# Context gate-up: the product of a tile behind the rows of the next turn, and half a head of rows moved from down to gate-up

## The diff under test

In the gate-up VectorE does half a head of rows first; the product of a tile then stands behind the half head that belonged to the next tile. The gate-up takes 5.5 heads of rows, and GpSimd fetches eight rows further there. The down projection takes the second half of that head first and has five halves in place of six. The number of heads entered per block in the bookkeeping is as before.

```diff
+    AHEAD = TOPK // 2
...
-            fetching(block, experts, heads)
+            fetching(block, experts, heads, AHEAD)
...
             @block.vector
             def _(dve):
-                def tile(t, j, turn):
-                    split_ahead(dve=dve, tile=(t, j, turn))
-                    if not isinstance(t, int):
-
-                        experts.use(dve, 0, 8 * j, 8 * j + 8, turn)
+                def product(t, j):
 
                     dve.wait_ge(act_ready.sem, act_ready.at(1) + t)
                     dve.tensor_tensor(hff[0][:, bass.ds(t * 512, 512)], silu[:, j, :],
                                       ps[:, j, 512:1024], ALU.mult).then_inc(unit_free[j].sem, 1)
-                with_last(11, dve, tile)
+
+                experts.use(dve, 0, 0, AHEAD)
+                with dve.Fori(0, heads - 1) as i:
+                    experts.use(dve, 0, AHEAD, TOPK, i)
+                    product(i * 2, 0)
+                    experts.use(dve, 1, 0, AHEAD, i)
+                    product(i * 2 + 1, 1)
+                experts.use(dve, heads - 1, AHEAD, TOPK)
+                product(8, 0)
+                experts.use(dve, heads, 0, AHEAD)
+                product(9, 1)
+                product(10, 0)
...
                 for t in range(DOWN_TILES):
-                    if t // 2 < heads:
-                        experts.use(dve, t // 2, 8 * (t % 2), 8 * (t % 2) + 8)
+                    head, half = divmod(t + 1, 2)
+                    if head < heads:
+                        experts.use(dve, head, AHEAD * half, AHEAD * half + AHEAD)
...
-                    product_wait(dve, t)
                     if t < 4:
                         continue
+                    product_wait(dve, t)
```

## The program it belongs to

```python
def peer_ffn(h, ...):            # per token: 8 heads x 16 chosen experts
    u = peer_u[ib]               # gathered rows of 1024
    act = gelu(einsum('btd,bthkd->bthk', hb, u))
    return einsum('bthk,bthkd->btd', gb * act, peer_v[ib])

def swiglu(h, w_gu, w_down):     # D_MODEL 1024, D_FF 2816
    gu = h @ w_gu
    return (silu(gu[..., :D_FF]) * gu[..., D_FF:]) @ w_down
```

## Baseline

| | before |
|---|---|
| time, median of 3 runs | 3455.86 us (3451.96 to 3457.59) |
| profiled execution | 3450.59 us, span 3448.8 us |
| PE busy | 2914.2 us (84%) |
| DVE busy | 2372.6 us (69%) |
| ACT busy | 1095.2 us (32%) |
| POOL busy | 967.5 us (28%) |
| DMA | 1034.12 MB, mean 300 GB/s |
| product (L2677) | 33 times, about 0.69 us each |

### Its profile

The page is one execution under the profiler, slowest core; times in us unless marked ns, Lnnn a source line. Parts: engine busy times, 40 slices in busy tenths (PEclk is TensorE's granted clock), DMA queues, the critical chain, the costliest instruction groups (busy, mean ns, idle before and its releaser), DMA issues. The chain is left out here.

```text
span 3448.8 us, 40030 instructions
## 1 busy us (share of the span) xinstructions
PE 2914.2 (84%) x14726; PEld 2169.6 (63%) x14726; DVE 2372.6 (69%) x3812; ACT 1095.2 (32%) x1623; POOL 967.5 (28%) x1028
## 2 busy tenths in 40 slices
PE   8899679948599879898599525777999999999999
PEld 7587268437386328695387212222788887887787
DVE  4657966687777666758876886565665675757665
ACT  3444110011100114443200101111554565656663
POOL 0000154565554560000344667777000000000000
PEclk9999689969799999999699858999999999999999
DMA  7765999999999994757999999999455455553253
GB/s 294 281 222 201 422 392 422 415 411 420 386 406 413 399 403 159 270 187 283 406 409 411 411 400 420 420 402 418 160 191 163 157 185 171 183 172 124 86 190 127
DMA packets 224549, 1034.12 MB, mean 300 GB/s; under 512 B 28816, under 2 KB 31376, under 8 KB 166288
## 3 DMA queue, kind: packets, MB, share of 16 engines
q1 hardware_dynamic: 76944, 495.19, 39.1%
q0 software_dynamic: 147456, 536.94, 38.7%
HBM read 1030.98 MB, written 1.05 MB: 299 GB/s over the span
## 5 line engine op out<-in xcount | busy, mean ns | idle before, releaser
L350 DVE TENSOR_TENSOR w_lo<-raw,w_hi 128x1024 fp32r<-128x1024 f32 (+1 forms) x460 | 547.4, 1205 | 419.5 <-ACT w_hi L337 418.6
L2168 POOL DMA_INDIRECT arena_layer<-in_peer_u,arena_layer x512 | 482.0, 941 | 1179.4 <-DVE arena_layer L2078 726.0
L2234 DVE CUSTOM_DVE_ANT_0 arena_layer<-arena_layer,ps 128x1024 f32<-128x1024 f32 x512 | 604.8, 1219 | 156.7 <-DMA arena_layer<-in_peer_u,arena_layer 124.9
L337 ACT ACTIVATE w_hi<-raw 128x1024 fp32r<-128x1024 f32 (+1 forms) x460 | 476.6, 1043 | 562.2 <-PE ps L740 382.2
L2230 DVE SCALAR_TENSOR_TENSOR ps<-arena_layer,ps 128x1024 f32<-128x1024 f32 x336 | 433.1, 1289 | 232.0 <-DMA arena_layer<-in_peer_v,arena_layer 220.7
L2168 POOL DMA_INDIRECT arena_layer<-in_peer_v,arena_layer x512 | 485.3, 948 | 267.7 <-DVE ps L2230 156.2
L777 PE MATMUL ps<-hT,w_hi 128*128 128x512 f32 x1408 | 494.3, 396 | 4.1 <-DVE hT L2844 4.1
L2268 PE MATMUL ps<-arena_layer,parts_context 128*128 128x512 f32 x704 | 349.0, 622 | 104.7 <-DMA arena_layer<-in_peer_v,arena_layer 96.9
L780 PE MATMUL ps<-hT,w_lo 128*128 128x256 f32 x1408 | 394.2, 280 | 0.0
L2268 PEld LDWEIGHTS ps<-arena_layer,parts_context 128*128 128x128 f32 x704 | 122.9, 193 | 327.4 <-issue 282.5
L740 PE MATMUL ps<-hT,w_hi 128*128 128x256 f32 x1664 | 302.9, 285 | 10.0 <-DVE hT L969 5.7
(11 more groups left out here) (397 smaller groups left out, 3545.1 us busy)
## 6 DMA issues: line engine op xcount, KB each, us to landing
raw<-in_ffn_w_gu SPq DMA_DIRECT2D x122, 1024.0 KB
raw<-in_ffn_w_down SPq DMA_DIRECT2D x54, 1024.0 KB
raw<-in_w_ada SPq DMA_DIRECT2D x48, 1024.0 KB
raw<-in_w_in SPq DMA_DIRECT2D x44, 1024.0 KB
raw<-in_w_mod SPq DMA_DIRECT2D x40, 1024.0 KB
w_whole<-in_w_mod SPq DMA_DIRECT2D x32, 1024.0 KB
w_whole<-in_ffn_w_gu SPq DMA_DIRECT2D x32, 1024.0 KB
raw<-in_conv_w_in SPq DMA_DIRECT2D x18, 1024.0 KB
```

What stands on the lines that cost most here:

```text
L337: act.activation(self.hi[:, k, 0:g.chunks(t)[k] * g.cols], self.part(g, t, slot, k // 2, g.starts(t, k), g.starts(t, k + 1)), ACT.Copy).th ...
L350: dve.tensor_tensor(self.lo[:, k, 0:n], self.part(g, t, slot, k // 2, g.starts(t, k), g.starts(t, k + 1)), self.hi[:, k, 0:n].bitcast(F32) ...
L2168: gp.indirect_dma_start(self.grow[:, slot % GR, :], None, self.tables[slot // half_way], bass.IndirectOffsetOnAxis(ap=self.index[:, k:k + ...
L2234: dve.tensor_tensor_reduce(row, row, self.tile, 1.0, 0.0, ALU.mult, ALU.add, cell).then_inc(row_used.sem, 1)
```

## A guess before measuring

Inside the context gate-ups TensorE and the DMA engines were both taken as full. Pairs of -4.5, +1 and +8 us, less 2 us of later DMA relief, gave about +2 us: 3458 us, range 3445 to 3468.

## Measured

Run time stayed within half a per cent, up by 0.20%.

The changed kernel takes 3461.7 us (median of 42 runs, 3452.2 to 3470.2) against 3455.06 us (median of 42, 3447.37 to 3462.55). The ratio is 1.0020, 95% interval 1.0014 to 1.0026: slower by an estimated 6.9 us, between 4.8 and 9.0.

What follows compares the result with a forecast made beforehand.

Steps and rivals of the forecast that it cites:

- the third pair: Third context gate-up and down: the down ended on TensorE, so fewer rows give nothing there; 8 us slower.
- TensorE stalls, and each gate-up ends 5 to 8 us later: Context gate-ups: eight more rows and products behind them make TensorE, which never waited, stall; each ends 5 to 8 us later.
- filling the early idle DMA: Start of each context gate-up: rows fill VectorE's 9.56 us wait and win idle DMA, 3 to 6 us a gate-up.
- the first pair wins 4 to 5 us, the second comes out slightly slower: First down ended on rows and wins about 10 us, net 4 to 5 faster; second about 1 us slower.
- 2 us of relief for later DMA: After the down projections: later DMA transfers gain 2 us, taken off the sum.
- The convolution gives nothing: Context convolution: the dropped wait gains nothing, since TensorE (25.94 of 26 us) and DMA (share 1.02) are full.
- The forecast way to the other side: Gate-ups: VectorE's lead lasts, TensorE never stalls, all downs shorten 3 to 4 us; about 3445 us; over 0.2% faster 0.22.

## Afterwards

### Why the prediction was right, and where it missed

**The main cause.** A tile's product (VectorE's multiplication of silu and the other half) frees the PSUM unit that TensorE needs two tiles on. Put behind eight more expert rows it comes too late, because the rows arrive at the pace of full DMA engines: in a gate-up's body before they moved 423 GB/s at share 1.02, and VectorE waited 31.2 of 110 us for rows. TensorE, which had never waited inside a gate-up, now does, and the eleven tiles take about 5 to 6.5 us longer (154.7 to 160.8 us in the first). With the new order alone, and no row moved out of the down projections, the kernel took 3476.45 us against 3454.21 (ratio 1.0052, interval 1.0038 to 1.0067), so the late product is what costs. The whole change measured +0.20%, because moving eight rows out of each down projection gives a part of it back, and only where the down had ended on rows.

What comes back is as long as the rows had been behind TensorE at the down's end. In the first down they were 11.1 us behind: the gate-up's tiles grew by 6.1 us and the pair of gate-up and down shrank by 4.9. In the second they were 4.3 us behind: tiles +6.5, pair +2.3. In the third TensorE was last: tiles +5.8, pair +5.1. With the change in the third pair alone the kernel took 3465.61 us against 3454.07 (ratio 1.0031, interval 1.0020 to 1.0042); with it in the first pair alone 3455.11 against 3454.21, no measurable difference.

These three pairs account for +2.5 us of the measured +6.9 (4.8 to 9.0), in both traces of the changed kernel. The other 4 us or so lie outside them and their cause is open.

**Right: TensorE stalls, and each gate-up ends 5 to 8 us later.** The tiles took 6.1, 6.5 and 5.8 us longer. The prediction named two costs, 10 us of DMA for eight more rows inside the gate-up and the product behind eight more rows. Only the second was needed: with the order alone changed TensorE still waited 2.12, 1.52 and 2.23 us in the first gate-up. With the rows alone moved, and each product in its old place, it never waited within the tiles, but stood idle 13.35 us ahead of the down instead of 1.98, and the kernel took 3480.24 us against 3454.21 (+0.81%). The two parts together cost less than either alone: with both, the moved rows are done by 608.93 us, while TensorE is still at the last tile (597.06 to 611.04), so they add nothing to the delay of the order.

The Trainium skill, "DMA: Bandwidth & Descriptors", section "Issuing engines are not separate DMA queues", says that transfers started by different engines run on the same 16 DMA engines and interleave. The trace agrees: in 100 us of the first gate-up's body the total stayed at 423 GB/s, while TensorE, which uses SyncE's weights, was busy for 96.4 us in place of 100 and VectorE, which uses GpSimd's rows, for 69.9 in place of 66.5.

**Right: filling the early idle DMA.** The prediction put this at 3 to 6 us a gate-up. Before, 48 rows were behind VectorE 543.51 - 452.71 = 90.8 us after the first matmul of the first gate-up; after, 535.90 - 450.25 = 85.7 us: 5.1 us earlier, just ahead of TensorE's first wait. At 80 rows the lead is 9.1 us (605.80 - 452.71 = 153.1, 594.25 - 450.25 = 144.0). The further 4 us are not recovered idle time: the DMA engines were full in both kernels, and TensorE, held by the late products, left more of them to the rows.

**Right: the first pair wins 4 to 5 us, the second comes out slightly slower.** -4.9 and +2.3 us, where -4.5 and +1 were forecast.

**Right in sign, too large: the third pair.** Forecast +8 us, the upper end of its own 5 to 8 for a gate-up; measured +5.1 and +4.8 in two traces. Fewer rows gave nothing there, as said: VectorE's wait for TensorE at the end of the down grew by 9.2 us, from 4.08 to 13.27. The gate-up grew by 5.8 us, and the down came out a little shorter: its first 32 matmuls took 13.90 us, before 14.94.

**Not borne out: 2 us of relief for later DMA.** The forecast took 2 us off for the transfers behind the down projections. Behind the second pair, up to the third gate-up, one trace has 537.3 us and the other 539.6, before 539.1: 1.8 us of relief in one and none in the other. The stretch behind the third pair up to the `x` feed-forward took 465.6 us before and 466.6 and 469.6 after. The third down leaves DMA time unused (389 GB/s at share 0.97, before 406 at 1.02). From the first gate-up to the `x` feed-forward the two traces are 2.9 and 8.0 us longer than the one before; +4.8 to +9.0 was measured over 42 runs.

The sum came close partly by luck. The forecast's three pairs make -4.5 + 1 + 8 = +4.5 us and the measured ones +2.5; all else was put at -2 us and must be about +4 (6.9 - 2.5). So the two misses have opposite signs, and the larger one is outside the pairs. Where it sits isn't shown, because a single trace can't place it: over all the kernels traced the stretch between the second and the third pair lies between 536.7 and 540.6 us and the later one between 465.6 and 471.5, the longest with the third pair alone changed, the shortest ones before and with the convolution alone changed (465.7).

**The convolution gives nothing.** The prediction expected nothing from the waits dropped there. With them alone dropped the kernel took 3455.84 us against 3454.21, ratio 1.0006 (0.9996 to 1.0016): no gain, as forecast, while a loss of up to 5 us can't be ruled out.

The forecast way to the other side, an early lead that lasts and TensorE never stalling, didn't come about: the lead of eight rows was used up by the middle of the gate-up, at 536.73 us, when tile 6 had to wait. Open is also why the third pair alone costs as much as or more than the whole change (intervals 1.0020 to 1.0042 and 1.0014 to 1.0026). If the parts simply added up, 11.5 us for the third pair and 0.9 for the first would leave a gain of some 5 us to the second pair and the convolution, and neither shows one; the second pair was not run alone.

### What to carry to other kernels

Before a consumer is put behind more work to fill a hole at the start of a stage, work out its lag at the end of the stage: here the product of the last tile but one came 12 us after that tile had left TensorE, of 14 that two PSUM units allow, and half a head of rows beside a tile takes an estimated 14.9 us (6.3 MB at 422 GB/s). Work moved out of a stage pays only if that stage ended on it; read for each instance which engine its last instruction waited for, since three instances of one function differed. Filling one engine's wait can still lose, if a wait comes up in its place on the engine that sets the stage's length: here VectorE lost a wait of 9.56 us, and TensorE got three.

### What was not expected of the hardware

A short wait of TensorE can cost more than itself. Behind the wait of 2.45 us in the first gate-up the next 128 matmuls took 29.58 us, not 27.79, with a granted clock of 0.90 and 0.93 in the 10 us stretches around it (a mix of 2.4 and 1.2 GHz) and 1.00 ahead of them. The length of the wait does not decide it: with the change in the first pair alone a wait of 2.08 us was followed by 29.58 us, and in the second trace of the whole change one of 2.46 us in the third gate-up by 27.89 us.

```profile
572.13 29.58 PE L740 MATMUL ps<-parts_context,w_whole 128*128 128x256 f32 x128 [2.08 <-DVE parts_context L2676]
...
1821.73 27.89 PE L740 MATMUL ps<-parts_context,raw 128*128 128x256 f32 x128 [2.46 <-DVE parts_context L2675]
```

The Trainium skill, "TensorE: Matmul & The Clock Gate", section "What's actually happening", describes a clock that is throttled by default and released by activity, at a moment that varies from run to run. The traces fit as far as they go: the clock was not the same behind waits of like length.

The profile of one execution can mislead about a 0.2% change: the first trace of the changed kernel had a span 0.6 us below that of before, while the medians of 42 runs put the kernel 6.6 us above. What could be compared were stretches between two landmarks: the three pairs differed from before by the same amounts in both traces, to 0.3 us, and the stretches between them did not. In the traces of the kernels above, the `x` feed-forward part, which none of them touches, lay between 941 and 949 us.
